# Two chunks between scores and turn, a longer way for the roots, and squares of the head tiles on ScalarE

### What does this kernel compute?

```python
def even_mixer(h, past, w_in, w_out, ...):
    aq, ak, av, iq, ik, iw, bq, bk, bv, bf = split_cols(h @ w_in, EVEN_SIZES)
    aq = rms_norm(aq.reshape(B, T, H_A, HEAD_DIM), a_qn)      # also ak, bq, bk; dq, dk in odd_mixer
    ...
    out_a = sparse_index_attention(aq, iq, iw, q_pos, ak_all, av_all, ik_all, k_pos, t5_table)
    out_b = forgetting_attention(bq, cum[:, offset:], q_pos, bk_all, bv_all, cum, k_pos)
    return jnp.concatenate([out_a, out_b], axis=-1) @ w_out, ...

def odd_mixer(h, past, w_in, w_out, d_qn, d_kn, d_rel):       # out_c, out_d in the same way
    ...

def trunk(x, ...):
    for i in range(DEPTH):                                    # 2
        y, st = even_mixer(...) if i % 2 == 0 else odd_mixer(...)
        x = x + y
        x = x + squared_relu_mlp(rms_norm(x, mlp_norm[i]), w_up[i], w_down[i])
```

### Which lines change?

The norm sums move to other windows; VectorE multiplies by the spread roots three windows after the sums instead of two. The squares are made by ScalarE, one window before the sums, and GpSimd's `squares` goes. The spread roots land in other tiles. Prompt jobs of A, B and D turn two windows after the scores instead of one, and values come at three instead of two; in C the sample jobs' turn, values and splitting come one window later. B, C and D start one window later. The wait for the attention results before the second kind of output matmul is per chunk. In D the mask is added to the bias on the host, and GpSimd's additions go.

```diff
 START = {
     "A": [23 + n for n in range(H)] + [43, 45],
-    "B": [1 + n for n in range(H)] + [9, 11],
-    "C": [1 + 3 * n for n in range(H)] + [25, 27],
-    "D": [1 + n for n in range(H)] + [9, 11],
+    "B": [1 + n for n in range(H)] + [10, 12],
+    "C": [2 + 3 * n for n in range(H)] + [26, 29],
+    "D": [1 + n for n in range(H)] + [10, 12],
 }
 SUMS_AT = {
-    "A": [("A", 0, 5), ("A", 1, 7), ("A", 2, 9), ("B", 0, 33), ("B", 1, 35), ("B", 2, 40)],
-    "B": [("B", 3, 0)],
-    "C": [("D", 0, 36), ("D", 1, 38), ("D", 2, 41)],
-    "D": [("D", 3, 0)],
+    "A": [("A", 0, 5), ("A", 1, 8), ("A", 2, 11), ("B", 0, 33), ("B", 1, 36), ("B", 2, 41)],
+    "B": [("B", 3, 1)],
+    "C": [("D", 0, 36), ("D", 1, 39), ("D", 2, 42)],
+    "D": [("D", 3, 1)],
 }
-W_DOTS_S, W_FOLD, W_DOTS, W_V_A, W_PICK, W_LF = 2, 4, 4, 10, 12, 13
+W_DOTS_S, W_FOLD, W_DOTS, W_V_A, W_PICK, W_LF = 2, 4, 4, 16, 12, 13
...
+            def spread_quad(ph, g):
+                return spread_rows if ph == "A" or g < 2 else proj[:, 12:16, :] if g == 2 else proj[:, 8:12, :]
...
# TensorE, out_pair (out_half no longer waits for all of it)
+                    if j == 0:
+                        pe.wait_ge(hid_low_ready, before - 1 + i)
# TensorE, attend (A, B, D)
-                for n in jobs_at(ph, w, 2):
+                for n in jobs_at(ph, w, 3, 2):
                     values(ph, n)
-                for n in jobs_at(ph, w, 1):
+                for n in jobs_at(ph, w, 2, 1):
                     turn(ph, n)
# TensorE, window_c
-                for n in jobs_at("C", w, 3, 2):
+                for n in jobs_at("C", w, 3):
                     values("C", n)
-                for n in jobs_at("C", w, 2, 1):
+                for n in jobs_at("C", w, 2):
                     if n < H:
                         later(n)
                     else:
                         turn_weights(n)
# ScalarE
+            def squares(ph, g):
+                if ph == "A":
+                    act.wait_ge(evacuated, G_SMALL)
+                else:
+                    act.wait_ge(evacuated, (G_INB if ph == "B" else G_IND + E_OUT0) + 4 + 2 * g + 2)
+                if g in (1, 3) or (ph == "A" and g):
+                    act.wait_ge(sem(ph + "_sums"), g)
+                elif ph == "B":
+                    act.wait_ge(*((sem("A_s_read"), H) if g == 0 else (sem("A_mixed"), H)))
+                elif ph == "D":
+                    act.wait_ge(hid_low_ready, hid_at["D"])
+                for i in range(2 * g, 2 * g + heads_of(ph, g) // 2):
+                    act.activation(pair_squares(ph, i), norm_pair(ph, i), ACT.Square).then_inc(sem(ph + "_squares"), 1)
...
             def prelude(ph, w):
+                for q in quads_at(ph, w, -1):
+                    squares(*q)
                 for q in quads_at(ph, w, 1):
                     spread_norm(*q)
# VectorE, prelude
-                for ph, g in quads_at(stage, w, 2):
+                for ph, g in quads_at(stage, w, 3):
# GpSimd
-            def squares(ph, first, end):
...
-                    pool.tensor_tensor(pair_squares(ph, i), pair, pair, ALU.mult).then_inc(sem(ph + "_squares"), 1)
...
-            masked("D", 0)
-            masked("D", 1)
-            squares("D", 6, 8)
...
# host, the bias of D
+        if ph == "D":
+            near = _np.where(chunked[None, 0:TP, 0:TP] < 0, neg, near)
```

More of the change, by code:

```diff
@@ L83 @@
 SUMS_AT = {
-    "A": [("A", 0, 5), ("A", 1, 7), ("A", 2, 9), ("B", 0, 33), ("B", 1, 35), ("B", 2, 40)],
-    "B": [("B", 3, 0)],
-    "C": [("D", 0, 36), ("D", 1, 38), ("D", 2, 41)],
-    "D": [("D", 3, 0)],
+    "A": [("A", 0, 5), ("A", 1, 8), ("A", 2, 11), ("B", 0, 33), ("B", 1, 36), ("B", 2, 41)],
+    "B": [("B", 3, 1)],
+    "C": [("D", 0, 36), ("D", 1, 39), ("D", 2, 42)],
+    "D": [("D", 3, 1)],
 }
 QUADS = [(ph, g) for ph, n in (("A", 3), ("B", 4), ("D", 4)) for g in range(n)]
-WINDOWS = {ph: s[-1] + (3 if ph == "A" else 4) for ph, s in START.items()}
+WINDOWS = {ph: s[-1] + {"A": 3, "B": 4, "C": 5, "D": 4}[ph] for ph, s in START.items()}
 IN_WINDOWS, OUT_WINDOWS = IN_B * CH, OUT_G * HALF_CH
-W_DOTS_S, W_FOLD, W_DOTS, W_V_A, W_PICK, W_LF = 2, 4, 4, 10, 12, 13
+W_DOTS_S, W_FOLD, W_DOTS, W_V_A, W_PICK, W_LF = 2, 4, 4, 16, 12, 13
 ROUNDS_P, ROUNDS_S = TOP_P // 8, TOP_S // 8
@@ L233, in build @@
         spread_rows = tmp[:, 0:4 * T].rearrange("p (f t) -> p f t", f=4)
-        spread_q0 = scr[:, 0:4 * T].rearrange("p (f t) -> p f t", f=4)
-        spread_q1 = [scr[:, at:at + 2 * T].rearrange("p (f t) -> p f t", f=2) for at in (3328, 9728)]
         def spread_pair(ph, i):
[L239 to L242, removed]
+            return spread_quad(ph, i // 2)[:, 2 * (i % 2):2 * (i % 2) + 2, :]
+        def spread_quad(ph, g):
+            return spread_rows if ph == "A" or g < 2 else proj[:, 12:16, :] if g == 2 else proj[:, 8:12, :]
         def spread_count(ph, g):
-            at = QUADS.index((ph, g))
-            return 16 * sum(2 if q[0] in "BD" and q[1] == 3 else 1 for q in QUADS[0:at + 1])
+            return 16 * (QUADS.index((ph, g)) + 1)
         sqs_dq = [scr[:, 2 * T * i:2 * T * (i + 1)].rearrange("p (f t) -> p f t", f=2) for i in range(2)]
@@ L262, in build @@
         mask_b, mask_bs = scr[:, 9216:9216 + WIDE], scr[:, 9600:9600 + TS]
-        mask_d = scr[:, 9216:9216 + WIDE]
         ik_p, ik_s = s3(4096, 2, TP), s3(4608, 2, L)
@@ L332, in HID, with out_pair @@
                 return hid(True, k)[:, 0, :], hid(False, k)[:, 0, :]
-            def out_pair(base, lead, half, j, window=None):
+            def out_pair(base, lead, half, j, before, window=None):
                 e = base + lead + OUT_G * half + j
@@ L355, in out_half @@
             def out_half(base, lead, half, before, window=None, windows=0):
-                pe.wait_ge(hid_low_ready, before)
                 for j in range(OUT_G):
-                    out_pair(base, lead, half, j, window)
+                    out_pair(base, lead, half, j, before, window)
                 for w in range(OUT_WINDOWS, windows):
@@ L463, in turn_v @@
                 if ph == "A":
-                    pe.wait_ge(sem("A_ln"), 3)
+                    pe.wait_ge(sem("B_cum_copied"), 1)
                     b = 6 + h
@@ L675, in window_c @@
                 prelude("C", w)
-                for n in jobs_at("C", w, 3):
+                for n in jobs_at("C", w, 4):
                     if n >= H:
                         turn_mixed("C", n)
-                for n in jobs_at("C", w, 3, 2):
+                for n in jobs_at("C", w, 3):
                     values("C", n)
-                for n in jobs_at("C", w, 2, 1):
+                for n in jobs_at("C", w, 2):
                     if n < H:
@@ L698, in forget @@
                 pe.wait_ge(sem("A_relu"), 10)
-                pe.wait_ge(sem("A_v_copied"), KV_A)
+                pe.wait_ge(sem("A_ln"), 3)
                 pe.wait_ge(sem("B_lf_past"), 16)
@@ L871, in spread_norm @@
                 act.wait_ge(sem("norm_stored"), 16 * (at + 1))
-                if g and (ph == "A" or g < 2):
+                if g:
                     act.wait_ge(sem(ph + "_normed"), 2 * g)
[L874 to L881, removed]
+                act.dma_start(spread_quad(ph, g)[:, 0:n, :], norm_rows[at:at + 1, 0:n, :].to_broadcast([P, n, T]))\
+                   .then_inc(sem("norm_spread"), 16)
             def copy_v(ph, h):
@@ L917, in pt_copy @@
                     act.wait_ge(sem(ph + "_mixed"), n - 1)
-                if ph == "A" and n == H:
-                    act.wait_ge(sem("B_normed"), 6)
                 act.wait_ge(sem(ph + "_turned"), n + 1)
@@ L1041, in window_c @@
                 prelude("C", w)
-                for n in jobs_at("C", w, 3):
+                for n in jobs_at("C", w, 3, 4):
                     mixed_high("C", n)
-                for n in jobs_at("C", w, 1):
+                for n in jobs_at("C", w, 2):
                     if n >= H:
                         copy_weights(n)
-                for n in jobs_at("C", w, 2):
+                for n in jobs_at("C", w, 3):
                     if n >= H:
@@ L1304, in logits @@
                 else:
-                    if ph == "A" or n < H:
-                        dve.wait_ge(sem(ph + "_addend"), n + 1)
+                    if ph == "A":
+                        dve.wait_ge(sem("A_addend"), n + 1)
                     else:
@@ L1354, in attend @@
                     logits(ph, n)
-                for n in jobs_at(ph, w, 2, 3 if ph in "BD" else 2):
+                for n in jobs_at(ph, w, 3, 3 if ph in "BD" else 2):
                     mixed_low(ph, n)
@@ L1695, in masked @@
                         pool.wait_ge(sem("A_sel_s"), 1)
-                elif ph == "B":
+                else:
                     if n == 0:
@@ L1699, in masked @@
                     m = mask_b if n < H else mask_bs
[L1700 to L1703, removed]
                 if ph == "B":
@@ L1720, in addends_beside @@
                     bias(ph, n)
```

(20 more changed lines are left out.)

### What does the profiler show before the change?

The page is one execution under the profiler, slowest core; times in us unless marked ns, Lnnn a source line. Parts: engine busy times, 40 slices in busy tenths (PEclk is TensorE's granted clock), DMA queues, the critical chain, the costliest instruction groups (busy, mean ns, idle before and its releaser), DMA issues.

```text
span 2607.7 us, 46987 instructions
## 1 busy us (share of the span) xinstructions
PE 2548.9 (98%) x19241; PEld 2504.6 (96%) x19241; DVE 1437.3 (55%) x1628; ACT 980.9 (38%) x1223; POOL 191.4 (7%) x189
## 2 busy tenths in 40 slices
PE   7999989999999999999999999999999999999998
PEld 7989889999999999999999998899999999999998
DVE  6577856754454454455644554667544544544543
ACT  4333444433333333333333443444333333333332
POOL 2011222200000000001300001222000000000000
PEclk9999999999999999999999999999999999999999
DMA  5545545444454544454555545544444454444453
GB/s 208 165 163 169 179 167 173 161 167 168 164 168 164 168 164 169 163 170 162 170 192 169 174 156 190 176 170 162 168 165 169 164 169 163 169 163 168 165 181 128
DMA packets 119059, 439.48 MB, mean 169 GB/s; under 512 B 14467, under 2 KB 14861, under 8 KB 116565
## 3 DMA queue, kind: packets, MB, share of 16 engines
q1 hardware_dynamic: 109440, 398.77, 45.1%
q0 software_dynamic: 6416, 31.46, 3.3%
q10 hardware_dynamic: 3012, 6.46, 0.7%
HBM read 426.37 MB, written 10.19 MB: 167 GB/s over the span
## 4 chain that ended last, share of the span: by engine, by line
PE 92%; DVE 4%; issue 1%; ACT 1%; DMA 1%; POOL 0%; SPq 0%; ACTq 0%; DVEq 0%; POOLq 0%
PE ps L382 27%; PE ps L384 27%; PE ps L383 27%; PE ps L348 3%; PE ps L350 2%; PE ps L349 2%; DVE w_low L1127 1%; ACT w_high L802 1%; PE ps L559 1%; PE ps L511 0%; DMA resid<-in_x 0%; POOL scr L1657 0%; DVE scr L1369 0%; DVE top L1367 0%; DMA scr<-norm_rows 0%
## 5 line engine op out<-in xcount | busy, mean ns | idle before, releaser
L1127 DVE TENSOR_TENSOR w_low<-raw,w_high 128x1024 fp32r<-128x1024 f32 x756 | 953.9, 1262 | 946.4 <-ACT w_high L802 943.9
L802 ACT CAST w_high<-raw 128x1024 fp32r<-128x1024 f32 x756 | 793.3, 1049 | 1459.5 <-PE ps L384 1358.3
L382 PE MATMUL ps<-x_parts,w_high 128*128 128x288 f32 x3472 | 1039.1, 299 | 20.3 <-DVE x_parts L1201 14.2
L383 PE MATMUL ps<-x_parts,w_high 128*128 128x288 f32 x3472 | 1025.2, 295 | 0.0
L384 PE MATMUL ps<-x_parts,w_low 128*128 128x288 f32 x3472 | 1023.7, 295 | 0.0
L382 PEld LDWEIGHTS ps<-x_parts,w_high 128*128 128x128 f32 x3472 | 654.1, 188 | 28.5 <-issue 17.9
L383 PEld LDWEIGHTS ps<-x_parts,w_high 128*128 128x128 f32 x3472 | 659.0, 190 | 2.1 <-issue 1.9
L384 PEld LDWEIGHTS ps<-x_parts,w_low 128*128 128x128 f32 x3472 | 658.1, 190 | 0.0
L382 PE MATMUL ps<-hid_parts_a,w_high 128*128 128x288 f32 x1024 | 303.1, 296 | 0.0
L384 PE MATMUL ps<-hid_high_b,w_low 128*128 128x288 f32 x1024 | 302.3, 295 | 0.0
L383 PE MATMUL ps<-hid_low_b,w_high 128*128 128x288 f32 x1024 | 302.3, 295 | 0.0
(11 more groups left out here) (335 smaller groups left out, 1831.7 us busy)
## 6 DMA issues: line engine op xcount, KB each, us to landing
raw<-in_w SPq DMA_DIRECT2D x756, 512.0 KB, 3.2
tmp<-norm_rows ACTq DMA_DIRECT2D x6, 576.0 KB, 4.4
resid<-in_x SPq DMA_DIRECT2D x4, 576.0 KB, 7.9
out_y<-resid POOLq DMA_DIRECT2D x8, 288.0 KB, 2.5
scr<-in_k_past_B POOLq DMA_DIRECT2D x2, 1024.0 KB, 5.8
scr<-in_v_past_B POOLq DMA_DIRECT2D x2, 1024.0 KB, 6.5
scr<-in_k_past_C POOLq DMA_DIRECT2D x2, 1024.0 KB, 6.9
scr<-in_v_past_C POOLq DMA_DIRECT2D x2, 1024.0 KB, 7.8
```

The costliest lines, as they stand in the source:

```text
L382: pe.matmul(out, wh, high, start=k == 0, stop=end and apart)
L383: pe.matmul(out_low, wh, low, start=k == 0 and apart, stop=False)
L802: act.copy(w_high[:, kk % 2, :], raw[:, kk, :]).then_inc(high_ready, 1)
L1127: dve.tensor_tensor(w_low[:, kk % 2, :], raw[:, kk, :], w_high[:, kk % 2, :].bitcast(F32), ALU.subtract)\
```

### How fast was the old version?

| | |
|---|---|
| median of 3 runs (lowest to highest) | 2612.36 us (2610.92 to 2613.93) |
| the profiled execution: own time, span | 2609.5 us, 2607.7 us |
| busy: TensorE, weight loads, VectorE, ScalarE, GpSimd | 98%, 96%, 55%, 38%, 7% |
| chain that ended last: TensorE, VectorE, ScalarE, DMA | 92%, 4%, 1%, 1% |
| 600 to 1000 us (MLP): TensorE busy, matmuls, granted clock | 400.00 us, 3024, 1.00 |
| 125 to 295 us (phase A): TensorE busy, granted clock | 164.76 us of 170, 1.00 |
| 365 to 430 us (phase B): TensorE busy, granted clock | 63.42 us of 65, 0.97 |
| 1660 to 1720 us (phase D): TensorE busy, granted clock | 57.69 us of 60, 1.00 |

### What was predicted before the run?

TensorE was taken to bound the kernel, busy in 98% of the span. Of 41 us lost beside attention, three fifths, 25 us, would be won: 2612.4 - 25 = 2587 us, range 2573 to 2603 us.

### What happened to the run time?

New time over old: 0.9874, so faster.

The changed kernel takes 2578.83 us (median of 4 runs, 2577.57 to 2579.63) against 2611.64 us for the kernel before (4 runs). The ratio is 0.9874 with a 95% interval of 0.9856 to 0.9891: 1.3% faster, 32.8 us by the medians. The profiled execution's span fell by 30.0 us, from 2607.7 to 2577.7 us.

The account below looks back on a forecast made before the run.

Parts of the forecast that it names:

- TensorE bounds the kernel: Whole kernel: TensorE is busy in 98% of the span; the change can only win back what it loses beside the attention phases.
- The loss was put at 41 us: Attention phases: TensorE idle 10.0 us and 12.6 us in two stretches, 7.2 us from the clock, 11.1 us in smaller stretches.
- The share that would be won, three fifths: Of the 41 us lost beside attention, 41 x 0.6 = 25 us won.
- some wait for the roots would stay: Two roots of window B and the rest were expected to keep some wait, hence three fifths; no size for it alone.
- The squares were to gain: Norm squares: made a chunk ahead of the sums by an engine busy 38%; TensorE's wait for GpSimd's squares was 7.2 us.
- The later turn: Turn and phase C's sample weights: one more chunk exceeds each wait there (8.4, 3.5 and 3.4 us).
- The way to a slower kernel: ScalarE, in order, holds up one chunk's rounding in 11 head groups: 35 us lost, 2631 us; chance of slower 0.06.
- The 16 us that this way counted as won: Within the slower outcome: only the turn and phase C won, 16 us, giving 2612 + 35 - 16 = 2631 us.

### Why was the prediction right, and where its size was off?

The forecast was 2587 us, 25 us faster, and 2578.8 us came, 32.8 us faster. Point by point:

- **TensorE bounds the kernel, and only its losses beside attention can be won: right.** It does the same matmuls, its idle time fell by 20.4 us, and the MLP stages gave nothing: the saving stands at 11.8 us from the first MLP to the end of C's projection and at 30 us from the second MLP on.
- **The loss was put at 41 us, from TensorE's idle time and its half-clock stretches in the attention phases: right in kind.** In the same stretches of the changed kernel about 11 us of idle time are left (3.4 in phase A, 3.0 and 0.2 around B, 4.6 and 0 around D), and 41 less 11 is about the 30 us that the profiled span lost.
- **The share that would be won, three fifths, was the term that was mis-sized.** The reason given was that some wait for the roots would stay. None did: with the roots asked for three windows after the sums VectorE has no wait for them in the trace; with two windows again it waits 3.3 us in one place, and the kernel takes 2588.6 us. But this wait was small before as well: in the kernel before VectorE waited for the roots once, for 1.9 us, and what TensorE felt of it is one wait of 3.0 us at 366 us, at the end of the chain with the two transfers of 3.9 and 6.5 us. The measured share is between 30.0 / 41 (profiled spans) and 32.8 / 41 (medians), three quarters to four fifths.
- **The squares were to gain from a place one chunk ahead of the sums and from ScalarE's free time; most of it is place.** With GpSimd making the squares at its old places in the changed kernel, the kernel took 2593.8 us, and with one group of them moved ahead of a wait that it does not need, 2583.8 us: TensorE's longest wait for them fell from 7.1 to 0.3 us. In the kernel before, the wait at that place was 3.3 of the 7.2 us.
- **The later turn was expected to take away each wait: only partly so.** Turning one window earlier again cost only 1.7 us by the trace (3.8 us by the medians, whose intervals overlap), because the values, one window later, meet a new wait of 3.8 us for the head before them.
- **The way to a slower kernel, ScalarE blocked in each of the 11 groups, did not come about:** the 21 squares on ScalarE take 0.68 us each and show no idle time in front of them. (The 16 us that this way counted as won are 15.3 us by its own rows, 8.4 + 3.5 + 3.4.)

The main cause of the measured gain is that several chains of other engines' work no longer end after the window in which TensorE, in program order, asks for them. TensorE's waits show it: 8.4 us for the prompt's probabilities and 7.2 us for the squares are gone, 6.9 us for phase C's sample weights have become 0.5 us, and of 5.3 us in four smaller waits 1.0 us is left; against this stand 3.8 us of the new wait in front of the values and 2 us more at the stream's own matmuls. Together that is the 20.4 us by which its idle time fell.

Put back into the changed kernel, the parts cost this. Phase C's sample turn is the largest piece of the gain at one spot (9 us between the chunks around it): put back alone it brought the 3.5 and 3.4 us waits back and took the kernel to 2586.0 us (7.2 us). The old windows of A, B and D together, with the squares left on ScalarE, took it to 2598.7 us (19.9 us, of which about 8 us belong to squares that came late in this run only). GpSimd's squares cost 5.0 us even where they stand well in its program. Not told apart is what the starts and the sums' windows bring by themselves. C's later start, the wait per chunk before the output matmuls and D's masks on the host were not undone in any run; by the traces a 1.6 us wait at C's start and a 1.3 us wait in front of the output matmuls are gone, and in the kernel before no instruction waited for GpSimd's masking.

The waits cost more than their length. In the kernel before, the granted clock was at half (1.2 of 2.4 GHz) for 3.4 us around 366 us, for 6.8 and 3.4 us around the two sample turns and for 3.4 us around 1633 us, each time during or right behind a wait of TensorE of 3.0 to 3.5 us; matmuls that start every 0.13 us at the full clock start every 0.24 us there. Three of these stretches, in windows of 10 us (the third number from the end is the mean clock):

```profile
365.00:375.00 10.00, 8.55 (x51) 8.26 (x52) 6.32 (x15) 5.05 (x14) 1.86 (x3) 0.83 0.30 93
1560.00:1570.00 10.00, 7.54 (x69) 7.08 (x69) 3.59 (x7) 3.37 (x5) 0.00 (x0) 0.66 0.33 126
1630.00:1640.00 10.00, 7.96 (x52) 7.37 (x53) 3.57 (x2) 2.95 (x7) 5.04 (x6) 0.83 0.63 233
```

In the changed kernel only one such stretch, of 3.4 us around 201 us, is left between the first 30 us and the last 10 us. That is 17 us at half clock before and 3.4 us after. With a matmul every 0.24 instead of 0.13 us, the 13.6 us between them are worth some 6 of the 9.6 us of busy time that the same matmuls no longer need (an estimate). The Trainium skill, "TensorE: Matmul & The Clock Gate", section "HAM oscillation — how this bites in real kernels", describes the same for waits on transfers: the matmuls that follow a wait start at the lower clock. This case's traces agree for the four waits of 3.0 to 3.5 us named here. They also show that a wait and half clock do not always go together: another wait of 3.0 us, which ended at 310 us, was followed by the full clock, and the stretch left in the changed kernel has no wait over 0.5 us in the 6 us before it, but just before it 2.7 us of matmuls of 2 to 8 columns.

### What carries over to other kernels?

In a pipeline by windows, compare for each step the length of the chain behind it with the windows given to it, and give the chains that end late one more window: a step that is one window later costs the critical engine little, as long as the buffers and the end of the phase allow it and no new wait stands behind it. Do not read what a part costs when it is put back as its share of the gain, since it also meets the parts that stay changed: GpSimd's squares at their old place made TensorE wait 7.1 us at a spot where the kernel before waited 3.3 us. And look in the trace for waits that the putting back itself makes: of the 19.9 us that the old windows of A, B and D cost together, about 8 us were squares that came late in that run only. Before moving work to a faster engine, look at what stands ahead of it in its own engine's program; moving one group of squares ahead of an unrelated wait gave back 9.9 us.

### What did the runs show of the hardware that was not expected?

GpSimd's product of a tile of the same 128x576 size took 1.14 to 1.17 us in 15 of 21 cases and 1.66 to 2.13 us in the other six, in one and the same run; ScalarE's square of it took 0.67 to 0.68 us in all 21 cases. Eight of each, from the run in which GpSimd makes the squares with one group moved ahead of the wait, then from the changed kernel (duration in ns, min/median/max, then the first and last start in us):

```profile
L1660 POOL TENSOR_TENSOR scr<-proj x8: 1141/1153/2128, 306.9 to 1632.3; 128x576 f32<-128x576 f32 x8
```

```profile
L866 ACT ACTIVATE scr<-proj x8: 667/676/682, 307.3 to 1631.3; 128x576 f32<-128x576 f32 x8
```

What makes the slower GpSimd products slow was not run. VectorE being busy does not decide it alone: it worked through the whole of a product that took 1.15 us (at 1584.5 us in that run).
